# Eight buffers for the first modulation loads, queries of B in full tiles, and the first latent norm's squares on GpSimd

## What was changed

The first eight modulation blocks get a buffer each (five extra ones, freed after the prompts' first norm) and are queued without a wait, `wkv`, `wq`, `wukv` and `wuq` behind them. The latents' chunks are asked for once `wq` has landed, no longer once blocks 4 and 6 have been multiplied. The prompts' queries of B are made in six tiles of 128 rows (four of plain dims, two heads each, and two of positional dims, four heads each) in place of sixteen pieces, and the copies out of PSUM are split accordingly. GpSimd squares the two latent chunks into `sqw`; the sums on TensorE and the two reciprocal roots stand ahead of blocks 8 to 10, and block 11 moves into the first attention unit, each unit's block one down.

```diff
@@ -257,6 +257,7 @@
         ld_rope = [sig("ld_rope%d" % i) for i in range(4)]
         ld_ctx = sig("ld_ctx")
         ld_wm = [sig("ld_wm%d" % i) for i in range(3)]
+        ld_w8 = [sig("ld_w8%d" % i) for i in range(8)]
         ld_wq, ld_wkv, ld_wuq, ld_wukv, ld_woe = (sig("ld_wq"), sig("ld_wkv"), sig("ld_wuq"), sig("ld_wukv"),
 ...
@@ -273,6 +274,7 @@
 
         n_sq, n_mm, n_rs, n_mul, n_out, n_msk = (sig("n_sq"), sig("n_mm"), sig("n_rs"), sig("n_mul"),
                                                  sig("n_out"), sig("n_msk"))
+        w_sq, w_mm = sig("w_sq"), sig("w_mm")
 
         r_sq, r_mm, r_rs = sig("r_sq"), sig("r_mm"), sig("r_rs")
         rp_g, rp_done = sig("rp_g"), sig("rp_done")
@@ -301,6 +303,7 @@
         xTp = mem.alloc("xTp", [8, TP], F32)
         xTs = mem.alloc("xTs", [8, TS], F32)
         wm = [mem.alloc("wm%d" % i, [8, 256], BF16) for i in range(3)]
+        wm8 = list(wm)
 
         def cst(name, a=None, b=None):
             lo, hi = CL[name]
@@ -317,18 +320,24 @@
         Y.dma_start(out=swap[:], in_=d_swap).then_inc(ld_swap.sem, ld_swap.dma())
 
 
         def mod_load(k):
             l, blk = MODS[k]
-            if k >= 3:
-                G.wait_ge(mod_mm.sem, k - 2)
-            G.dma_start(out=wm[k % 3][:], in_=d_wmod[l, blk]).then_inc(ld_wm[k % 3].sem, ld_wm[k % 3].dma())
+            if k >= 8:
+                G.wait_ge(mod_mm.sem, k - 7 if k < 11 else k - 2)
+            w, sg = (wm8[k], ld_w8[k]) if k < 8 else (wm[(k - 8) % 3], ld_wm[(k - 8) % 3])
+            G.dma_start(out=w[:], in_=d_wmod[l, blk]).then_inc(sg.sem, sg.dma())
 
         def mod_pe(k, h):
-            T.wait_ge(ld_wm[k % 3].sem, 16 * (k // 3 + 1))
+            w = wm8[k] if k < 8 else wm[(k - 8) % 3]
+            if k < 8:
+                T.wait_ge(ld_w8[k].sem, 16)
+            else:
+                T.wait_ge(ld_wm[(k - 8) % 3].sem, 16 * ((k - 8) // 3 + 1))
             room(h)
             for m in range(2):
                 for kc in range(8):
-                    i = T.matmul(banks[h.b][:, m * 2:m * 2 + 2], wm[k % 3][:, kc, m * 128:(m + 1) * 128],
+                    i = T.matmul(banks[h.b][:, m * 2:m * 2 + 2], w[:, kc, m * 128:(m + 1) * 128],
                                  siluc[:, kc, :], start=(kc == 0), stop=(kc == 7))
             i.then_inc(mod_mm.sem, mod_mm.one())
 
@@ -413,10 +422,10 @@
             T.matmul(banks[N.h.b][:, 0:N.n], onesb[:], sqr[g % 4][:, 0:N.n], start=(c == 0), stop=(c == 7)
                      ).then_inc(n_mm.sem, n_mm.one())
 
-        def norm_rstd(N):
+        def norm_rstd(N, done=None):
 
             n = N.n
-            A.wait_ge(n_mm.sem, N.g[7] + 1)
+            A.wait_ge(*(done or (n_mm.sem, N.g[7] + 1)))
             if N.slot in rs_users:
                 A.wait_ge(n_mul.sem, rs_users[N.slot].mul_done)
             A.activation(N.rs[:, 0:n], banks[N.h.b][:, 0:n], AF.Ln, bias=epsb[:, 0:1], scale=1.0 / 1024).then_inc(N.h.empty, 1)
@@ -491,18 +500,17 @@
         wuq = mem.alloc("wuq", [3, 1024], BF16)
         woute = mem.alloc("woute", [8, 1024], BF16)
         hTp = mem.alloc("hTp", [8, TP], BF16)
-        for k in range(3):
+        wm8 += [mem.alloc("w8%d" % i, [8, 256], BF16) for i in range(3, 8)]
+        for k in range(8):
             mod_load(k)
         G.dma_start(out=wkv[:], in_=d_wkv).then_inc(ld_wkv.sem, ld_wkv.dma())
-        for k in range(3, 8):
-            mod_load(k)
         G.dma_start(out=wq[:], in_=d_wq).then_inc(ld_wq.sem, ld_wq.dma())
+        G.dma_start(out=wukv[:], in_=d_wukv).then_inc(ld_wukv.sem, ld_wukv.dma())
+        G.dma_start(out=wuq[:], in_=d_wuq).then_inc(ld_wuq.sem, ld_wuq.dma())
+        Y.wait_ge(ld_wq.sem, 16)
         for ci in range(2):
             a, b, kb = CHUNKS[ci]
-            Y.wait_ge(mod_mm.sem, 4 + 2 * ci)
             Y.dma_start(out=xTs[:, :, a:b], in_=d_xc[ci]).then_inc(ld_xc[ci].sem, ld_xc[ci].dma())
-        G.dma_start(out=wukv[:], in_=d_wukv).then_inc(ld_wukv.sem, ld_wukv.dma())
-        G.dma_start(out=wuq[:], in_=d_wuq).then_inc(ld_wuq.sem, ld_wuq.dma())
         for k in range(8, 11):
             mod_load(k)
         G.dma_start(out=woute[:], in_=d_woute).then_inc(ld_woe.sem, ld_woe.dma())
@@ -513,6 +521,15 @@
         A.wait_ge(gm_done.sem, 1)
         A.wait_ge(mod_add.sem, 8)
         norm_apply(NP, 0, 0, 0, hTp)
+        mem.free(*["w8%d" % i for i in range(3, 8)])
+
+        sqw = mem.alloc("sqw", [8, TS], BF16)
+        G.wait_ge(mod_mm.sem, 8)
+        for ci in range(2):
+            a, b, kb = CHUNKS[ci]
+            G.wait_ge(ld_xc[ci].sem, 16)
+            for c in range(8):
+                G.tensor_tensor(sqw[:, c, a:b], xTs[:, c, a:b], xTs[:, c, a:b], ALU.mult).then_inc(w_sq.sem, w_sq.one())
 
         Qap = mem.alloc("Qap", [4, TP], BF16)
         Qbp = mem.alloc("Qbp", [8, TP], BF16)
@@ -548,7 +565,11 @@
         gx_.h = hold(ring(), told=False)
         hkb += [hold(ring(), readers=2) for m in range(2)]
         hvb = [hold(ring()) for t in range(4)]
-        hub = [hold(ring()) for h in range(8)]
+
+        hn, hpq = [], []
+        for g in range(2):
+            hn += [hold(ring()), hold(ring())]
+            hpq.append(hold(ring()))
 
         def p_lin(h, w, c0, rows):
             room(h)
@@ -602,14 +623,12 @@
                 ins.then_inc(hvb[t].full, 1)
             T.wait_ge(ld_wuq.sem, 16)
             T.wait_ge(hx[2].empty, hx[2].done)
-            for h in range(8):
-                room(hub[h])
-                for kc in range(3):
-                    T.matmul(banks[hub[h].b][0:64, :], wuq[:, kc, h * 64:h * 64 + 64], cqp[:, kc, :], start=(kc == 0), stop=(kc == 2))
-                for kc in range(3):
-                    ins = T.matmul(banks[hub[h].b][64:96, :], wuq[:, kc, 512 + h * 32:544 + h * 32], cqp[:, kc, :],
-                                   start=(kc == 0), stop=(kc == 2))
-                ins.then_inc(hub[h].full, 1)
+            for g in range(2):
+                for h, c0 in ((hn[2 * g], 256 * g), (hn[2 * g + 1], 256 * g + 128), (hpq[g], 512 + 128 * g)):
+                    room(h)
+                    for kc in range(3):
+                        ins = T.matmul(banks[h.b], wuq[:, kc, c0:c0 + 128], cqp[:, kc, :], start=(kc == 0), stop=(kc == 2))
+                    ins.then_inc(h.full, 1)
 
         def p_scalar():
             square_act(gk_, 0, TP)
@@ -633,9 +652,14 @@
             for m in range(4):
                 A.wait_ge(hkb[m].full, hkb[m].at)
                 A.copy(Kbp[0:64, 2 * m, :], banks[hkb[m].b][0:64, :]).then_inc(hkb[m].empty, 1)
-            for h in range(0, 8, 2):
-                A.wait_ge(hub[h].full, hub[h].at)
-                A.copy(Qbp[0:96, h, :], banks[hub[h].b][0:96, :]).then_inc(hub[h].empty, 1)
+            for m in (0, 2):
+                A.wait_ge(hn[m].full, hn[m].at)
+                A.copy(Qbp[0:64, 2 * m, :], banks[hn[m].b][0:64, :])
+                A.copy(Qbp[0:64, 2 * m + 1, :], banks[hn[m].b][64:128, :]).then_inc(hn[m].empty, 1)
+            A.wait_ge(hpq[1].full, hpq[1].at)
+            for j in range(4):
+                ins = A.copy(Qbp[64:96, 4 + j, :], banks[hpq[1].b][32 * j:32 * j + 32, :])
+            ins.then_inc(hpq[1].empty, 1)
 
         def p_vector():
             V.memset(Vap[:, :, 64:128], 1.0)
@@ -675,9 +699,15 @@
                 V.wait_ge(hvb[t].full, hvb[t].at)
                 V.tensor_copy(Vbp[:, t].rearrange("p m (b d) -> p m b d", d=64)[:, :, 0:3:2, :],
                               banks[hvb[t].b].rearrange("p (m b d) -> p m b d", m=4, b=2)).then_inc(hvb[t].empty, 1)
-            for h in range(1, 8, 2):
-                V.wait_ge(hub[h].full, hub[h].at)
-                V.tensor_copy(Qbp[0:96, h, :], banks[hub[h].b][0:96, :]).then_inc(hub[h].empty, 1)
+            for m in (1, 3):
+                V.wait_ge(hn[m].full, hn[m].at)
+                V.tensor_copy(Qbp[0:64, 2 * m, :], banks[hn[m].b][0:64, :])
+                V.tensor_copy(Qbp[0:64, 2 * m + 1, :], banks[hn[m].b][64:128, :]).then_inc(hn[m].empty, 1)
+                if m == 1:
+                    V.wait_ge(hpq[0].full, hpq[0].at)
+                    for j in range(4):
+                        ins = V.tensor_copy(Qbp[64:96, j, :], banks[hpq[0].b][32 * j:32 * j + 32, :])
+                    ins.then_inc(hpq[0].empty, 1)
 
         def p_sync():
             Y.wait_ge(hk.empty, hk.done)
@@ -863,16 +893,24 @@
         units += prompt_units(4, lambda m, half, a, b: Qbp[0:96, 2 * m + half, a:b],
                               lambda m, half, a, b: Kbp[0:96, 2 * m + half, a:b],
                               lambda m, t, half: Vbp[:, t, m, 64 * half:64 * half + 128], SC_B, lambda m: OTp[:, 4 + m, :],
-                              lambda m: [(hub[2 * m].empty, hub[2 * m].done), (hub[2 * m + 1].empty, hub[2 * m + 1].done),
+                              lambda m: [(hn[m].empty, hn[m].done), (hpq[m // 2].empty, hpq[m // 2].done),
```

(22 more changed lines are left out.)

## The program it belongs to

```python
m = silu(cond) @ w_mod[l] + b_mod[l]              # 24 blocks of 256 outputs a layer: shifts, scales, gates
h = rmsnorm(x, g_mix_norm) * (1 + sc1) + sh1      # sc1 and sh1: the first eight blocks loaded
q_a, k_a, v_a, cq, ckv, kpe = split(h @ w_in)
q_b = (rmsnorm(cq) @ w_uq).reshape(B, T, 8, 64 + 32)   # mixer B: per head 64 plain and 32 positional dims
k_b, v_b = from rmsnorm(ckv) @ w_ukv, kpe
o = concat(attend(q_a, k_a, v_a), attend(q_b, k_b, v_b)) @ w_out
x = x + g1 * o                                    # then a gated ConvFFN, then layer 1
```

## Baseline

| what | value |
|---|---|
| time, three runs | 1564.34, 1569.88 and 1516.43 us (median 1564.34) |
| profiled execution, its own time | 1516.11 us |
| its span, slowest core (all eight) | 1514.6 us (1503.5 to 1514.6) |
| busy TensorE / ScalarE / VectorE / GpSimd | 84% / 53% / 46% / 4% |
| granted TensorE clock, mean of the core shown | 0.868 |
| chain that ended last, waits for `w_mod` | 5% of the span |
| one `w_mod` block, as it lands | 512.0 KB |
| `xTp` / each `xTs` chunk, as they land | 2048.0 KB / 1544.0 KB |
| `xTs`: issue to landing, median | 48.3 us |
| `wkv` / `wq` / `woute`, as they land | 1152.0 / 1792.0 / 2048.0 KB |

### Its profile

How to read it: one execution, slowest core, us unless ns; L and a number is a source line. 1 busy time by engine, 2 the same in 40 slices (tenths; PEclk the granted TensorE clock), 3 DMA queues, 4 the chain that set the end, 5 groups by cost and what they waited for, 6 DMA issues and landing times.

```text
span 1514.6 us, 24863 instructions; the slowest of 8 cores (1503.5 to 1514.6 us)
## 1 busy us (share of the span) xinstructions
PE 1272.8 (84%) x7509; PEld 624.8 (41%) x7509; DVE 702.0 (46%) x1253; ACT 800.0 (53%) x1320; POOL 67.7 (4%) x129
## 2 busy tenths in 40 slices
PE   1676678536899999979999999989699988999994
PEld 0323344213322233334555555546233355666542
DVE  0324656223723322336766651155755547666313
ACT  2435466315699999876533331162766637444211
POOL 1000000010000000000000000000000000000000
PEclk7785698657899999999999999989755589999997
DMA  9984333684510000009433303390000000644143
GB/s 182 192 170 85 79 72 57 153 167 84 106 27 2 1 1 1 1 1 171 78 68 57 65 7 58 61 172 18 1 1 1 2 1 7 107 72 69 22 75 130
DMA packets 27722, 99.37 MB, mean 66 GB/s; under 512 B 4624, under 2 KB 8112, under 8 KB 26064
## 3 DMA queue, kind: packets, MB, share of 16 engines
q0 software_dynamic: 19568, 74.76, 28.9%
q1 hardware_dynamic: 8032, 23.02, 5.2%
HBM read 165.37 MB, written 5.83 MB: 113 GB/s over the span
## 4 chain that ended last, share of the span: by engine, by line
PE 75%; DVE 8%; DMA 7%; issue 6%; ACT 3%; DVEq 0%; SPq 0%; ACTq 0%; POOL 0%; POOLq 0%
PE ps L1435 22%; PE ps L746 12%; PE ps L1500 11%; PE ps L758 11%; DMA wm<-w_mod 5%; PE ps L928 4%; PE ps L1014 3%; PE ps L413 2%; PE ps L557 2%; DMA tab<-ropeB 2%; PE ps L1597 1%; ACT pt L784 1%; DVE ot L821 1%; DMA xTp<-xp 1%; PE ps L1264 1%
## 5 line engine op out<-in xcount | busy, mean ns | idle before, releaser
L784 ACT ACTIVATE pt<-ps 128x772 bf16<-128x772 f32 (+7 forms) x496 | 353.1, 741 | 71.7 <-PE ps L758 63.9
L1435 PE MATMUL ps<-h2s,wup 128*128 128x387 bf16 (+3 forms) x1408 | 199.3, 300 | 1.6 <-DVE actT L1484 1.2
L1448 ACT ACTIVATE ct<-ps,consts 128x512 f32<-128x512 f32 (+2 forms) x132 | 88.3, 670 | 174.4 <-PE ps L1435 138.5
L1500 PE MATMUL ps<-actT,wdn 128*128 128x512 bf16 (+1 forms) x880 | 177.7, 358 | 0.0
L1435 PE MATMUL ps<-h2p,wup 128*128 128x512 bf16 x704 | 161.6, 382 | 4.1 <-ACT h2p L446 2.2
L1435 PEld LDWEIGHTS ps<-h2s,wup 128*128 128x128 bf16 x1408 | 136.6, 97 | 64.3 <-issue 2.5
L1473 DVE SCALAR_TENSOR_TENSOR ct<-ps,consts,ct 128x510 f32<-128x510 f32 (+3 forms) x132 | 81.3, 616 | 92.4 <-ACT ct L1448 91.0
L1500 PEld LDWEIGHTS ps<-actT,wdn 128*128 128x128 bf16 x880 | 85.6, 97 | 85.7
L817 DVE COPY rt<-ps 64x386 f32<-64x386 f32 (+1 forms) x24 | 14.5, 605 | 200.6 <-PE ps L746 200.5
L331 PE MATMUL ps<-siluc,wm 128*128 128x2 bf16 x768 | 25.6, 165 | 96.0 <-DMA wm<-w_mod 80.1
L1435 PEld LDWEIGHTS ps<-h2p,wup 128*128 128x128 bf16 x704 | 69.0, 98 | 84.8 <-issue 9.1
(11 more groups left out here) (208 smaller groups left out, 1610.5 us busy)
## 6 DMA issues: line engine op xcount, KB each, us to landing
wm<-w_mod POOLq DMA_DIRECT2D x48, 512.0 KB, 9.7
wup<-w_up_r POOLq DMA_DIRECT2D x44, 512.0 KB, 6.1
wdn<-w_down_r POOLq DMA_DIRECT2D x16, 704.0 KB, 7.5
woute<-w_out_e POOLq DMA_DIRECT2D x2, 2048.0 KB, 27.8
xc<-xc SPq DMA_DIRECT2D x2, 2048.0 KB, 14.1
xTs<-xc SPq DMA_DIRECT2D x2, 1544.0 KB, 48.3
wino<-w_in_o POOLq DMA_DIRECT2D x1, 2560.0 KB, 36.6
xTp<-xp SPq DMA_DIRECT2D x1, 2048.0 KB, 12.2
```

Of the source, the lines that this page charges most:

```text
L784: A.activation(pt[t % 6][:nk, :, a:b], ps[:nk, h.b:h.b + 2, a:b], AF.Exp, scale=un["scale"]).then_inc(h.empty, 1)
L1435: ins = T.matmul(banks[h.b][:, 0:c1 - c0], wup[q % 4][:, kc, w0:w0 + 128], U["h"][:, kc, c0:c1], start=(kc == 0), stop=(kc == 7))
L1448: A.activation(ct[i % 4][:, 0:v1 - v0], banks[hg.b][:, s_:s_ + v1 - v0], AF.Identity, bias=cb[:, jj:jj + 1], scale=cw[:, jj, 1:2]).then_in ...
L1500: ins = T.matmul(banks[h.b][:, 0:ch["n"]], wdn[q % 2][:, jj, :], actT[:, jj, ch["off"]:ch["off"] + ch["n"]], start=(jj == 0), stop=(jj == ...
```

## Measured

Run time stayed within half a per cent, down by 0.41%.

The changed kernel takes 1511.98 us (median of 15 runs, the lowest 1509.56) against 1518.27 us before (median of 15 as well). The ratio is 0.9959, with a 95% interval from 0.9946 to 0.9971: 6.2 us less. That is clear of the noise, and a third of the 19 us forecast. Three of each fifteen runs, two of the three times given ahead of the prediction among them (1564 and 1570 us), fell in a slower state in which some cores show a lower granted clock, and every ratio here leaves such runs out.

A forecast was written before the change was run, and what follows sets the result against it. Bounds: DMA for the first 50 us, TensorE in the prompts' projections, one load and successive short steps from 98.44 to 116.07. Savings 7.5 + 7.5 + 9 - 5 = 19 us took 1516 to 1497, range 1482 to 1540.

The forecast's parts named there:

- The loads ahead of the first projection: Up to 50 us, blocks no longer waiting for buffers: first projection at 42.5 in place of 50.05, 7.5 us saved.
- The queries in tiles of 128: Queries of B, 86.31 to 98.44 us: 18 matmuls take 4.6 us where 48 took 12.1, 7.5 us saved.
- The two terms together: Loads up to the first projection and queries of B, up to 98.44 us: 7.5 us saved by each.
- From the end of the queries to the first score: 98.44 to 116.07 us: sums, three blocks and a root leave 8.5 of 17.6 us, 9 saved.
- GpSimd's squares: Squares of the latents ahead of the sums: assumed ready in time, with no cost of their own in the 19 us.
- My slower case: Sixteen GpSimd squares, 3 us each, behind a late second chunk end near 130 us; attention 14 us later, kernel 1530.
- Block 11: Its load waits for block 8's buffer; the 6.89 us wait moves into the first attention unit, about 5 given back.
- What is gained ahead of the attention reaches the end: Everything the change touches lies ahead of the attention in one chain, so the 19 us should reach the end.

## Afterwards

### Why the prediction was mostly wrong

The forecast was 19 us less (1516 to 1497), within a range of 1482 to 1540 that holds the measured 1512. The direction was right, the size three times too large. **The main cause: after the change the DMA, not TensorE, bounds the kernel up to the attention, and the latents' first two chunks come too late.** They are asked for at 56.8 us and land only at 91.3, because `woute` (2048 KB, which nobody reads before 165 us) and three modulation blocks go through the same full DMA engines. The change removed none of those bytes: up to 96 us both kernels had landed the same 12.19 MB of GpSimd's queue and 6.3 to 6.4 MB of the hardware queue, and the second chunk landed at 96.1 us where it had been 95.7. TensorE was through with its projections at 84.3 us on the slowest core, at 81.8 in the mean of the eight, and waited. With `woute` alone moved behind the chunks the first of them was there at 78.4 us and the kernel took 1502 us (ratio 0.9895 to the kernel before, where the change alone has 0.9959).

Point by point:

- **The loads ahead of the first projection: right, over-sized at first.** I put the first projection at 42.5 us in place of 50.05, with the eight blocks no longer waiting for buffers. It started at 46.6: `wkv`, issued at 5.9 us, landed 40.4 us later, at 46.3, since this stretch landed 172 GB/s and not the 185 that I had divided by. The 185 had 0.88 MB of unconverted latents among its 5.55 MB, which take the engines less time (the first point of the last section). The trace names ScalarE as what ended the wait, but ScalarE's first part of `hTp` was done at about 41.6; the wait was for `wkv`. The projections then had one wait of more than 1 us, 2.13 us, and the queries of B began at 80.28 in place of 86.31: 6.0 us saved where I had 7.5 (7.2 in the mean of the eight cores). The slowest core was granted the lower clock for longer: 0.67 from 46 to 56 us, where another core that began at 45.35 had 0.84.
- **The queries in tiles of 128: right on TensorE, worth nothing to the time of the changed kernel.** They took 4.05 us in place of 12.1, 8 us saved where I had 7.5. The two terms together were forecast at 15 us, and at the end of the queries 14.1 were there (15.4 in the mean). But with them put back into sixteen pieces in the changed kernel, the latents' keys started at 183.0 us against 183.3, and the ratio was 0.9974 against 0.9959, intervals overlapping. The saving ends in the wait for the chunks. Alone in the kernel before, where TensorE was busy to the end, the tiles gave 0.9986 (0.9964 to 1.0008), with the latents' keys 2.8 us sooner.
- **From the end of the queries to the first score, 8.5 us in place of 17.6: the step that failed.** I counted the sums, three blocks and a root, with GpSimd's squares ready in time, and 9 us saved. It measured 21.4 us (84.33 to 105.76), 3.8 more than before: 7.0 until the chunks are there, then sixteen squares of 0.82 us, one after another, 12.6 us in all, then three blocks. In the mean of the cores it was 24.1 us, where the kernel before took 17.0. I had written that the chunks land "at some 70 to 80, just in time", and had seen that they share the DMA with `woute`, but never divided the bytes by the rate. Two things were missing. They were asked for at 56.8 us, not 52, where the kernel before had asked at 33.6 and 39.5. Whether asking as early as before would help the changed kernel was not tried. And they do not travel alone: `wukv`, `wuq`, three blocks and `woute` (512, 768, 1536 and 2048 KB) make 8.1 MB with the chunks' own 3088 KB, which at the 200 GB/s landed from 57 to 91 us is about 40 us and not the 18 to 28 that I had allowed; the second chunk took 38.6.
- **GpSimd's squares: left out of the sum, a smaller part of the same failed step.** My slower case gave them 3 us each, which came from no row; one took 0.82 us, and they followed each other every 0.79 us. But sixteen behind the late chunks stand wholly in the chain, with the sums waiting for each. With `woute` held back and the chunks early, the stretch from the queries to the first score was 12.7 us (80.82 to 93.54 on the slowest core, 12.6 in the mean). So of the 12.9 us by which my 8.5 was short on the slowest core, 8.7 went with the late chunks; the other 4.2, by difference, stay with the squares and with the second chunk, which landed at 83.0 there, still behind the queries. With squares and sums back on ScalarE, where eight take 3.43 us and not 6.3, the kernel took about 1517 us, but there the blocks' loads went out sooner and the chunks landed later still (100.7 and 109.5 us), so that run does not price the squares. In the changed kernel the squares, ahead of the blocks' loads in GpSimd's stream, held those loads back and kept the DMA free for the chunks.
- **Block 11: its wait seen, and somewhat larger.** The load of block 11 must wait for block 8's buffer, and I gave back 5 us for it; TensorE stood 6.49 us before it in the first unit, and the lead over the kernel before shrank by 4.5 us from the first score to the latents' keys. Multiplying blocks 8 to 10 ahead of the sums and loading 11 to 13 ahead of the squares removed the wait, and gained nothing (0.9974): these loads pushed the chunks from 91.3 to 99.2 us.
- **What is gained ahead of the attention reaches the end: right.** The latents' keys started 5.8 us sooner on the slowest cores (184.37 against 190.15), and the span was 6.0 us shorter.

With both orders mended, `woute` behind the chunks and the blocks ahead of the sums, the attention started at 94.6 us and the kernel took 1497 us (ratio 0.9859, 0.9829 to 0.989). So some 20 us were to be had with this change, but only with the right bytes first in the queue. That this kernel meets the 1497 us forecast for another one is partly luck: its squares still cost what I had left out, and it has no wait for block 11 in the first unit, for which I had given 5 us back.

### What to carry to other kernels

When a change makes an engine finish sooner in a stretch where the DMA is full, first add up the bytes that must land before each point of the chain, in the order in which the queues hold them, and divide by the rate that the trace shows there: an earlier finish that then waits for those bytes is worth nothing. A load that is issued early "because it can be" is not free; hold back what is needed late until what is needed next has landed, and see what is queued behind it. A wait that is removed by loading sooner can come back as another transfer's wait, so try such edits together and not only one by one.

### What the runs showed that I had not expected

- The DMA engines land f32 that stays f32 much faster than what is converted to bf16. From 20 to 50 us of the changed kernel nearly all bytes were converted ones (5.15 of 5.17 MB): 172 GB/s at a full share. From 91 to 97 us of the same kernel only the hardware queue moved, with the second chunk and the stores of keys and values, all f32 that stays f32: 335 GB/s at a share of 93%. Counting landed bytes alike, as I did, undervalues the converted ones. Each landed byte of them is two bytes read, since the weights lie in memory as f32; counted as read, 172 is an estimate of 344 GB/s, close to the 335.
- A GpSimd multiplication of 128x386 f32 into bf16 took 818 ns, each of the sixteen within 6 ns. The Trainium skill ("GPSIMD Engine Reference", section 3.1) gives about 2.6 cycles an element for two inputs; at the 1.2 GHz of its specifications that is an estimate of 836 ns, and the trace agrees.
- TensorE's granted clock fell while it was idle or fed one matmul at a time. The stretch from 50 to 86 us was granted 0.92 of 2.4 GHz; from 86 to 99 us, idle up to 92.28 us and then with the sums fed one by one, 0.53, near the lower level of 1.2 GHz, and the sums' matmuls of 128x386 are recorded with 480 ns each. With `woute` held back, the first nine, right behind the projections, have about 323 ns, and the later ones 480 again. Here the lower clock cost nothing in the sums themselves, since the squares came only every 0.79 us.
